# Own start addresses for the split tiles of the feed-forward stages, and the plain form of the last one

## What was changed

Before, each phase allocated one `weights_split` tile of three slots, then a gap of `offset` words, then `h_split` and `hidden_split`. Now each of the three weight slots, `hidden_split` and `h_split` is an allocation of its own with 64 spare words (256 bytes) of 4 bytes, and starts at its own "home" within them. Nothing else of the loops changes, but the last feed-forward takes the plain form. The start of `h_split` less that of a weight slot, and of `hidden_split` less the down slot, modulo 64 words:

| phase | h less slot, before | h less slots 0, 2, after | hidden less slot 1, before, after |
|---|---|---|---|
| ffn_0 | 16 | 56, 60 | 16, 4 |
| ffn_1 | 32 | 44, 52 | 32, 56 |
| ffn_2 | 48 | 36, 40 | 48, 60 |
| ffn_3 | 8 | 24, 28 | 8, 52 |
| ffn_4 | 48 (wide) | 12, 20 | 48, 0 |

```diff
+HOMES = 64
-        def phase(name, size, splits, offset=0):
+        def phase(name, size, splits, homes=None):
...
                 if splits:
-                    wsplit = get("weights_split", [P, 3, 2, CH], F32R)
-                    if offset:
-                        get("offset", [P, offset], F32)
-                    space["splits"] = dict(wsplit=wsplit,
-                                           hs=get("h_split", [P, DT, 2, T], F32R),
-                                           hids=get("hidden_split", [P, 2, 2, 2, T], F32R))
+                    made = []
+                    for n, (home, shape) in enumerate(zip(homes, [[2, CH]] * S + [[2, 2, 2, T], [DT, 2, T]])):
+                        size = int(np.prod(shape))
+                        v = get(f"split_{n}", [P, HOMES + size], F32R)[:, home:home + size]
+                        axes = "abcd"[:len(shape)]
+                        made.append(v.rearrange(f"p ({' '.join(axes)}) -> p {' '.join(axes)}", **dict(zip(axes, shape))))
+                    space["splits"] = dict(wsplit=made[:S], hids=made[S], hs=made[S + 1])
...
-            with phase("ffn_0", 5120, True, 16):
+            with phase("ffn_0", 5120, True, (8, 0, 4, 4, 0)):
...
-            with phase("attention", 10320, False), nc.sbuf_tensor("attention_offset", [P, 112], F32), \
+            with phase("attention", 10320, False), nc.sbuf_tensor("attention_gap", [P, 48], F32), \
...
-            with phase("ffn_1", 5120, True, 32):
+            with phase("ffn_1", 5120, True, (20, 0, 12, 56, 0)):
...
-            with phase("ffn_2", 5120, True, 48):
+            with phase("ffn_2", 5120, True, (28, 0, 24, 60, 0)):
...
-                with phase("ffn_3", 8192, True, 8):
+                with phase("ffn_3", 8192, True, (40, 0, 36, 52, 0)):
...
-            with phase("ffn_4", 8192, True, 48):
+            with phase("ffn_4", 8192, True, (52, 0, 44, 0, 0)):
...
-                f["sums"] = carve(2, 2, T)
-                run(core, project, FeedForward(core, hf, f, tail, before=project, wide=True))
+                run(core, project, FeedForward(core, hf, f, tail, before=project))
```

More of the change, by code:

```diff
@@ L504, in up_wide @@
                     pe.wait_ge(self.summed.sem, p * 2 + (self.summed.base + t - 1))
-                w = wsplit[:, (c + t) % S, :, :]
+                w = wsplit[(c + t) % S][:, :, :]
                 for half in range(2):
@@ L531, in up @@
                     pe.wait_ge(gated.sem, p * 2 + (gated.base + t - 3))
-                w, bank = wsplit[:, (c + t) % S, :, :], core.ps[4 + 2 * par + t]
+                w, bank = wsplit[(c + t) % S][:, :, :], core.ps[4 + 2 * par + t]
                 for half in range(2):
@@ L549, in down @@
                 pe.wait_ge(self.before.tail.h_dve.sem, self.before.tail.h_dve.base + 4)
-            w = wsplit[:, c % S, :, :]
+            w = wsplit[c % S][:, :, :]
             for t in range(2):
@@ L609, in act_first @@
         raw = core.weight(act, self.first)
-        core.nc.scalar.copy(self.f["wsplit"][:, 0, 0, :], raw).then_inc(self.split_hi.sem, 1)
+        core.nc.scalar.copy(self.f["wsplit"][0][:, 0, :], raw).then_inc(self.split_hi.sem, 1)
         if self.own_h:
@@ L618, in act_second @@
         raw = self.core.weight(act, self.first + self.slots.place(1))
-        self.core.nc.scalar.copy(self.f["wsplit"][:, 1, 0, :], raw).then_inc(self.split_hi.sem, 1)
+        self.core.nc.scalar.copy(self.f["wsplit"][1][:, 0, :], raw).then_inc(self.split_hi.sem, 1)
     def dve_second(self, dve):
@@ L623, in dve_second @@
         dve.wait_ge(self.split_hi.sem, self.split_hi.base + 2)
-        core.nc.vector.tensor_tensor(wsplit[:, 1, 1, :], core.wbuf[:, (self.first + self.slots.place(1)) % NSLOT, :],
-                                     wsplit[:, 1, 0, :].bitcast(F32), ALU.subtract).then_inc(core.used.sem, 2)
+        core.nc.vector.tensor_tensor(wsplit[1][:, 1, :], core.wbuf[:, (self.first + self.slots.place(1)) % NSLOT, :],
+                                     wsplit[1][:, 0, :].bitcast(F32), ALU.subtract).then_inc(core.used.sem, 2)
     def dve_first(self, dve):
@@ L629, in dve_first @@
         dve.wait_ge(self.split_hi.sem, self.split_hi.base + 1)
-        core.nc.vector.tensor_tensor(wsplit[:, 0, 1, :], core.wbuf[:, self.first % NSLOT, :], wsplit[:, 0, 0, :].bitcast(F32),
+        core.nc.vector.tensor_tensor(wsplit[0][:, 1, :], core.wbuf[:, self.first % NSLOT, :], wsplit[0][:, 0, :].bitcast(F32),
                                      ALU.subtract).then_inc(self.first_lo.sem, 1)
@@ L712, in act @@
                 act.wait_ge(core.used.sem, before.first + c)
-            nc.scalar.copy(wsplit[:, c % S, 0, :], raw).then_inc(self.split_hi.sem, 1)
+            nc.scalar.copy(wsplit[c % S][:, 0, :], raw).then_inc(self.split_hi.sem, 1)
             waiting = q
@@ L823, in dve @@
             dve.wait_ge(self.split_hi.sem, self.split_hi.base + c + 1)
-            nc.vector.tensor_tensor(wsplit[:, c % S, 1, :], core.wbuf[:, (self.first + at(c)) % NSLOT, :],
-                                    wsplit[:, c % S, 0, :].bitcast(F32), ALU.subtract).then_inc(used.sem, 2 if c == 1 else 1)
+            nc.vector.tensor_tensor(wsplit[c % S][:, 1, :], core.wbuf[:, (self.first + at(c)) % NSLOT, :],
+                                    wsplit[c % S][:, 0, :].bitcast(F32), ALU.subtract).then_inc(used.sem, 2 if c == 1 else 1)
             if c in slots.after:
@@ L935, in split @@
             pe.wait_ge(self.w_lo.sem, self.w_lo.base + half + 1)
-            w = wsplit[:, half + 1, :, :]
+            w = wsplit[half + 1][:, :, :]
             for i in range(4):
@@ L958, in w_hi @@
             raw = core.weight(act, self.first + c)
-            nc.scalar.copy(wsplit[:, c + 1, 0, :], raw).then_inc(self.w_hi.sem, 1)
+            nc.scalar.copy(wsplit[c + 1][:, 0, :], raw).then_inc(self.w_hi.sem, 1)
         for k in range(4):
@@ L976, in w_lo @@
             dve.wait_ge(self.w_hi.sem, self.w_hi.base + c + 1)
-            nc.vector.tensor_tensor(wsplit[:, c + 1, 1, :], core.wbuf[:, (self.first + c) % NSLOT, :],
-                                    wsplit[:, c + 1, 0, :].bitcast(F32), ALU.subtract).then_inc(self.w_lo.sem, 1)
+            nc.vector.tensor_tensor(wsplit[c + 1][:, 1, :], core.wbuf[:, (self.first + c) % NSLOT, :],
+                                    wsplit[c + 1][:, 0, :].bitcast(F32), ALU.subtract).then_inc(self.w_lo.sem, 1)
         self.tail.dve_column(dve)
```

## The program it belongs to

```python
def swiglu(h, wi, wo):
    a, g = jnp.split(h @ wi, 2, axis=-1)
    return (a * jax.nn.silu(g)) @ wo

def swiglu_2(u, w1, w3, w2):
    return (jax.nn.silu(u @ w1) * (u @ w3)) @ w2
```

## Baseline

| | |
|---|---|
| time, median of 3 | 2170.58 us |
| profiled execution | 2173.23 us, span 2171.5 us |
| PE busy | 2092.6 us, 96% |
| PEld (weight loads) busy | 1857.7 us, 86% |
| DVE busy | 1619.1 us, 75% |
| ACT busy | 980.7 us, 45% |
| DMA | 450.97 MB, mean 208 GB/s |
| mean granted TensorE clock | 0.988 |

### Its profile

One profiled execution on the slowest core, in us unless ns is written; L12 is line 12 of the kernel. 1 busy time (PEld: TensorE's weight loads), 2 busy tenths in 40 slices (PEclk: granted clock), 3 DMA queues, 4 the chain that ended last, 5 costly groups with the idle time before them and its releaser, 6 DMA issues. The chain is left out here.

```text
span 2171.5 us, 37131 instructions
## 1 busy us (share of the span) xinstructions
PE 2092.6 (96%) x15732; PEld 1857.7 (86%) x15732; DVE 1619.1 (75%) x2319; ACT 980.7 (45%) x1353; POOL 6.8 (0%) x9
## 2 busy tenths in 40 slices
PE   7999999999999999999999899999999999999998
PEld 5899999887899999987999788988799986768886
DVE  3877877767788798775887778786787776667556
ACT  3434534437544454343544466544454453225443
POOL 0000000000000000000000000001000000000000
PEclk9999999999999999999999999999999999999999
DMA  9866588430589868843888211300388722215541
GB/s 388 335 247 251 225 318 337 166 117 1 223 351 369 315 253 313 329 155 146 328 345 322 78 59 65 129 24 3 127 361 354 311 100 90 102 39 213 204 174 39
DMA packets 65813, 450.97 MB, mean 208 GB/s; under 512 B 7959, under 2 KB 9112, under 8 KB 12696
## 3 DMA queue, kind: packets, MB, share of 16 engines
q1 hardware_dynamic: 65688, 449.24, 53.8%
HBM read 448.16 MB, written 1.05 MB: 207 GB/s over the span
## 5 line engine op out<-in xcount | busy, mean ns | idle before, releaser
L539 PEld LDWEIGHTS banks<-ffn_h_split,ffn_weights_split 128*128 128x128 f32 x6336 | 754.4, 188 | 14.1 <-DVE ffn_weights_split L630 4.7
L539 PE MATMUL banks<-ffn_h_split,ffn_weights_split 128*128 128x256 f32 x6336 | 758.3, 280 | 7.2 <-DVE ffn_h_split L651 6.0
L824 DVE TENSOR_TENSOR ffn_weights_split<-weight_ring,ffn_weights_split 128x2048 fp32r<-128x2048 f32 x223 | 510.2, 2288 | 223.6 <-ACT ffn_weights_split L713 223.4
L713 ACT CAST ffn_weights_split<-weight_ring 128x2048 fp32r<-128x2048 f32 x223 | 424.3, 1903 | 166.6 <-PE banks L557 156.1
L557 PE MATMUL banks<-ffn_weights_split,ffn_hidden_split 128*128 128x512 f32 x1512 | 362.7, 395 | 2.5 <-DVE ffn_hidden_split L750 2.4
L557 PEld LDWEIGHTS banks<-ffn_weights_split,ffn_hidden_split 128*128 128x128 f32 x1512 | 280.6, 189 | 64.8 <-DVE ffn_hidden_split L750 2.9
L780 DVE CUSTOM_DVE_ANT_0 weight_ring<-weight_ring,first_arena,cols 128x1024 f32<-128x1024 f32 x196 | 240.4, 1279 | 0.4 <-ACT first_arena L723 0.4
L677 ACT ACTIVATE ffn_arena<-banks 128x256 f32<-128x256 f32 x132 | 50.7, 384 | 400.3 <-PE banks L539 400.3
L512 PE MATMUL banks<-ffn_h_split,ffn_weights_split 128*128 128x512 f32 x352 | 125.1, 398 | 0.3 <-DVE ffn_h_split L651 0.2
L514 PE MATMUL banks<-ffn_h_split,ffn_weights_split 128*128 128x256 f32 x352 | 98.9, 281 | 0.0
L121 ACT CAST weight_ring_split<-weight_ring 128x2048 fp32r<-128x2048 f32 x38 | 72.2, 1905 | 55.1 <-DMA weight_ring<-in_weights 35.3
(11 more groups left out here) (418 smaller groups left out, 2649.7 us busy)
## 6 DMA issues: line engine op xcount, KB each, us to landing
weight_ring<-in_weights SPq DMA_DIRECT2D x407, 1024.0 KB, 5.0
first_arena<-in_norm_rows SPq DMA_DIRECT2D x12, 512.0 KB, 7.1
first_arena<-in_c_rows SPq DMA_DIRECT2D x4, 512.0 KB, 11.1
first_arena<-in_ctx_rows SPq DMA_DIRECT2D x2, 1024.0 KB
h<-in_ctx SPq DMA_DIRECT2D x1, 1024.0 KB, 18.2
side<-in_x SPq DMA_DIRECT2D x1, 1024.0 KB
x<-in_x_rows SPq DMA_DIRECT2D x1, 1024.0 KB
hyena_tables<-in_hy_filt SPq DMA_DIRECT2D x1, 1024.0 KB
```

The source lines that it names most:

```text
L539: last = nc.tensor.matmul(bank[:, half * T:half * T + T], w[:, x, sl], hs[:, k, y, :], start=(k == 0 and x + y == 0), stop=(k == DT - 1 an ...
L713: nc.scalar.copy(wsplit[:, c % S, 0, :], raw).then_inc(self.split_hi.sem, 1)
L824: nc.vector.tensor_tensor(wsplit[:, c % S, 1, :], core.wbuf[:, (self.first + at(c)) % NSLOT, :], wsplit[:, c % S, 0, :].bitcast(F32), ALU. ...
```

## Timing with the edit

Run time stayed within half a per cent, up by 0.24%.

The changed kernel takes 2177.36 us, the median of 20 runs (2169.63 to 2180.41), beside 2170.66 us for the kernel before (20 runs, 2166.13 to 2180.29). The ratio is 1.0024 with a 95% interval of 1.0016 to 1.0031: slower by a quarter of a per cent.

The account below looks back on a forecast made before the run. TensorE was taken to set the time, without gaps between groups. Up projections summed to -9.4 us (-5.9, -8.6, +3.3, +1.8, about 0), down projections about -1; a little less than the sum gave 2162 us, range 2142 to 2181.

Parts of the forecast that it names:

- the interpolation: Up groups in all feed-forwards: times at new distances read between four measured ones, period 64 words; together -9.4 us.
- That term: ffn_0 and ffn_1: up groups of 11.19 us at 56, 60 and 11.16 at 44, 52 words; -5.9 and -8.6 us.
- The losses: ffn_2 and ffn_3: up groups of 11.37 us at 36, 40 and 11.52 at 24, 28 words; +3.3 and +1.8 us.
- The down groups: Down projections, measured at 5.74 us at 32 words and 5.66 at 48: about -1 us in all.
- counter-case: All feed-forwards: 48 a lone good place, new distances cost 11.55 us like 32; 10 us more, 2181 us; slower had chance 0.17.
- the last stage's plain form: ffn_4: plain form at 12, 20 words takes 11.29 us less overlap, against 11.31 wide; about 0 us.
- disturb each other: Feed-forward matmuls: weight load and matmul stream read tiles whose relative start makes them clash more or less; up groups 11.07 to 11.55 us.

## Review

### Why the prediction was wrong

**The step that failed is the interpolation.** The prediction read four pace values of the kernel before (h 8, 16, 32 and 48 words behind the weight slot: up groups of 11.36, 11.46, 11.55 and 11.07 us) as points of a smooth curve and took 11.16 to 11.19 us for 44, 52, 56 and 60 words. Measured were 11.51 to 11.55 us, as at 32. That term was to bring 14.5 us in the first two phases; their loops changed by +0.5, +0.4, 0.0 and -1.2 us. The losses were foreseen in kind and too small: 11.37 us forecast for 36 and 40 words against 11.55 measured, 11.52 for 24 and 28 against 11.66. The down groups, forecast at -1 us, gave -0.3. With gains of 14.5 us gone and the losses larger, a forecast of 9 us less became 6.7 us more. The prediction's own counter-case, that 48 is a lone good place and every other distance costs what 32 does, named 2181 us. It was near the kernel's 2177.36, and for the larger part by the same way: it put 5.3 us on ffn_2, which lost 4.3.

**The main cause: the change gave up the one plain phase that ran the short rhythm, which cost 4.3 us, and put no other phase into it.** The change's further loss is 2.4 us in ffn_3, which went from one long rhythm to a longer one. A matmul of 256 columns follows the one ahead of it after 113.3 ns in that rhythm and after 116.7 to 120 ns in the others, with PE busy throughout and the clock granted in full (1.00, the 2.4 GHz level) in both. In ffn_2, moved from 48 to 36 and 40 words, the pair went from 16.40 to 16.88 us and the loop from 147.6 to 151.9 us; in ffn_3, moved from 8 to 24 and 28 words, the pair went from 16.80 to 17.07 us. The proof that the start addresses do it is the changed kernel with other homes alone: all weight slots 48 words from h and the hidden tiles 48 words from their slot, in all phases, took 2142.0 us (median of four; 0.9883 of the kernel before on that chip) against 2177.36 us (1.0024), and 16.40 us a pair in all seven loops of its profiled execution. The kernel before with 48 words in all phases took 2147.36 us, so neither the separate allocations nor the traffic of a phase is behind it. Nor is it the place of a tile taken alone: counted modulo 64 words from the start of a phase's block, the one kernel has its slots at 16 words and h at 0, the other its slots at 0 and h at 48, and both run 16.40 us; only the distance is the same.

**The distance makes the short rhythm possible; the entry into the loop decides whether it is taken.** This is what I lacked most. At 48 words a loop has both: the same kernel, with 48 words in ffn_2 alone, ran that loop at 16.40 us a pair in one execution and at 16.82 in two others, and between two executions on one chip the whole time differed by 3.72 us, as much as that loop (147.7 and 151.4 us). Of the 21 loops in all traces that had the plain form and 48 words both from slot to h and from slot to hidden tiles, 18 ran short and 3 long, and each kept from its second pair to its end the rhythm that it had there. That they keep it because no group waits and nothing shifts the sequence is argued, not shown. At no other distance did a whole loop run short: 8 to 60 words were all between 116.7 and 120 ns, though at 44 words the groups of one opening (the up groups ahead of the loop) ran near 113.4 ns and the loop fell back. With h at 48 words but the hidden tiles at 0 or 52, two loops ran long, one of them after a first pair in the short rhythm; one trace of each is too few to say that the hidden tiles forbid it. What in the entry tips a loop (a wait, or the phase of the load against the stream) is not settled. It isn't the rhythm of the opening alone: with the same homes in all phases, the last feed-forward ran its opening from the second chunk on at 117.8 ns a matmul, and its loop short. The steps of the first down group may hold the sign: with all three slots at 48 words, the two loops that stayed long had a mean of 229.9 ns from start to start there, and none of the 16 that ran short had that one (228.8 to 228.9 in nine, 230.2 in one, 233.4 to 233.5 in four, and a wait inside the group in two). Two long loops are too few to make a rule of it.

**The neighbourhood of 48 is not a slope.** Means of 48 matmuls in the loops (of one slot's chunk, to about 0.1 ns), h less slot in words and ns a matmul, of the traces here:

| 8 | 12 | 16 | 20 | 24 | 28 | 32 | 36 | 40 | 44 | 48 | 52 | 56 | 60 |
|---|---|---|---|---|---|---|---|---|---|---|---|---|---|
| 116.7 | 116.8 | 117.7 | 118.0 | 119.8 | 119.9 | 118.7 or 120.0 | 120.0 | 117.3 to 118.6 | 117.8 to 118.7 | 113.6 or 117.8 | 117.7 to 118.4 | 118.3 | 118.4 |

Seen beside the long rhythm of 48 words, 117.8 ns, the curve is nearly flat there: the 113.6 belongs to another branch, not to the curve that I drew through it. (12, 20, 24, 28, 36 and 60 words were run only with the other up slot at another distance, which may shift them; in the loop where one slot lay at 48 and the other at 40, each took two values in turn.)

**What held.** That nothing waits in the loops and that the pace of the matmuls there is nearly all that moves (6.0 of the span's 7.1 us), that the last stage's plain form is worth about nothing at 12 and 20 words (11.27 us to the next group, forecast 11.29, 11.31 when wide), and that at 48 words it is worth 0.40 us a pair: 16.40 against 16.80.

**On the weight load.** The prediction took the weight load and the moving stream to disturb each other. The Trainium skill, in "TensorE: Matmul & The Clock Gate", section "Step-by-step: what each phase is for", says that loading the next tile's weights doesn't steal read bandwidth from the running matmul. No run here tests that sentence by itself. What the runs show is that the distance between the starts of the two operands, modulo 256 bytes, goes with steps from 113.3 to 120 ns between the same matmuls, up to 6%. They don't show which part of the chip makes it so; that a clash of the two reads is the mechanism stays a guess.

### What to carry to other kernels

Where TensorE never waits and identical groups still differ in time between stages, compare the start addresses of the stationary and the moving tiles early: here one distance, 48 words, used everywhere, is worth 1.1 to 1.2%. Don't interpolate between addresses: measure each one, and look at whole loops. If a kernel's times fall into heaps some microseconds apart, a loop that keeps one of two rhythms is one possible reason; profile more than one execution before a single trace is taken for the kernel's pace.

### What was not expected of the hardware

- A sequence of equal matmuls can keep a rhythm over a whole feed-forward: 113.3 ns, or a repeating pattern such as 120, 117, 123 ns from start to start. The second feed-forward of ffn_1, in the kernel before, ran that pattern in one execution, 17.10 us a pair, and the first one's 118.7 ns in another, 16.97 us a pair.
- Moving h and the hidden tiles by 16 bytes (44 to 48 words behind the slots) changed a pair from 16.82 to 16.40 us in ffn_0, in the executions that were profiled.
- The down groups follow: 5.49 us from the start of one to the next up group behind 113.3 ns up groups at 48 words, and 5.51 or 5.60 in a long rhythm at the same distances.
